# Moving the second half of the gate and up weights to other buffers and another time of loading

### What does this kernel compute?

```python
mp = _adaln(c_prompt, w_ada, b_ada)                      # six vectors per row: silu(c) @ w_ada + b_ada
q, k, v, u, gv = _project(_modulate(yp, mp[0], mp[1]), w_in, pos_p, sgu_ln_g, sgu_ln_b)
mix = concat([_attn_prompt(q, k, v, sinks), _sgu_prompt(u, gv, w_s, b_s)]) @ w_o
yp = layer_norm(ALPHA * yp + mp[2] * mix, ln1_g, ln1_b)  # x1
h2 = _modulate(yp, mp[3], mp[4])
ffn = (silu(h2 @ w_gate) * (h2 @ w_up)) @ w_down         # 1024 -> 2816 -> 1024
yp = layer_norm(ALPHA * yp + mp[5] * ffn, ln2_g, ln2_b)
# and the same for the sample rows, with a cache of keys and values
```

### Which lines change?

The ring of w_ada moves from `RH` to `RX`, exactly onto the first three of six separate buffers for the second half's pieces (gate 0, up 0, gate 1). The x and x1 buffers lie under the other three. The other mixer buffers move from `RX` to `RH`, under `hidT` and the second `h2T`; `vext` gets a place of its own, and three small tables move into `WA`. The three pieces over the ring are issued by GpSimd in period 14, after the last w_ada product; the other three after the last x1 stores, then two pieces of w_down.

```diff
-        wgb = RX.t[:, 0:8 * HFF].rearrange("p (k n) -> p k n", k=8)
-        wub = RX.t[:, 8 * HFF:22528].rearrange("p (k n) -> p k n", k=8)
+        wgb, wub = [], []
+        for f0, f1 in HALF_B:
+            for l_ in (wgb, wub):
+                l_.append(RX.take((f1 - f0) * 1024, BF16).rearrange("p (k n) -> p k n", k=8))
+        RX.at = 0
+        ring = [RX.take(4096, BF16) for _ in range(NSLOT)]
         xinb = [RX.take(D) for _ in range(NXB - 1)]
         x1s = [RX.take(D), RX.take(D)]
-        rt = RX.take(320).rearrange("p (a b) -> p a b", a=4)
-        u_sb = RX.take(512)
...
         RH = Region("RH", 29184)
-        ring = [RH.take(4096, BF16) for _ in range(NSLOT)]
+        hidT = RH.t[:, 0:NF * 384].rearrange("p (f n) -> p f n", f=NF)
+        h2T = [RH.t[:, NF * 384 + s * 3072:NF * 384 + (s + 1) * 3072].rearrange("p (k n) -> p k n", k=8) for s in range(2)]
+        qkb = RH.take(640, BF16)
+        qkT = RH.take(1280, BF16).rearrange("p (s n) -> p s n", s=2)
+        PT = RH.take(2048, BF16)
...
+        RH.at = NF * 384 + 3072
+        gvf = RH.take(512)
+        u_sb = RH.take(512)
+        xn = RH.take(D, BF16)
...
+            def load_piece(dst, w, n, sems):
+                f0, f1 = HALF_B[n]
+                e.dma_start(out=dst[n], in_=w[:, HFF + f0 * 128:HFF + f1 * 128].rearrange("(k p) n -> p k n", p=128)).then_inc(sems[n], 16)
...
+                if p == 14:
+
+                    e.wait_ge(s_adamm, ADA_NO[11])
+                    load_piece(wgb, w_gate, 0, d_wgb)
+                    load_piece(wub, w_up, 0, d_wub)
+                    load_piece(wgb, w_gate, 1, d_wgb)
                 if p == NPOS:
 
                     e.wait_ge(s_zu, NQ)
                     load_down(*WD[0], d_wd[0])
-                if p == NPOS + 1:
-
-                    e.wait_ge(s_wo, NQ)
-                    for n, (f0, f1) in enumerate(HALF_B):
-                        e.dma_start(out=wub[:, :, f0 * 128:f1 * 128],
-                                    in_=w_up[:, HFF + f0 * 128:HFF + f1 * 128].rearrange("(k p) n -> p k n", p=128)).then_inc(d_wub[n], 16)
...
             e.wait_ge(d_x1[0], x1_stored(15)[1])
             e.wait_ge(d_x1[1], x1_stored(16)[1])
-            for n, (f0, f1) in enumerate(HALF_B):
-                e.dma_start(out=wgb[:, :, f0 * 128:f1 * 128],
-                            in_=w_gate[:, HFF + f0 * 128:HFF + f1 * 128].rearrange("(k p) n -> p k n", p=128)).then_inc(d_wgb[n], 16)
+            load_piece(wub, w_up, 1, d_wub)
+            load_piece(wgb, w_gate, 2, d_wgb)
+            load_piece(wub, w_up, 2, d_wub)
+            e.wait_ge(s_wo, NQ)
             for n in (1, 2):
                 load_down(*WD[n], d_wd[n])
...
-                wg, wu, fl = (wga, wua, f) if f < NFH else (wgb, wub, f - NFH)
+                wg, wu, fl, n_ = wga, wua, f, 0
+                if f >= NFH:
+                    n_ = (f - NFH) // 4
+                    wg, wu, fl = wgb[n_], wub[n_], f - NFH - HALF_B[n_][0]
```

More of the change, by code:

```diff
@@ L206, in build_nc @@
         mhalf = sb("mhalf", [128, 1], F32)
-        badaT_sb = sb("badaT_sb", [128, 48], F32)
         siluT = sb("siluT", [128, 8, 17], BF16)
-        posb = sb("posb", [128, 18], F32)
-        invb = sb("invb", [128, 8], F32)
+        vext = sb("vext", [128, 3, 2, 65], BF16)
         st = sb("st", [128, 12], F32)
@@ L253, in build_nc @@
         wsTs_sb = WA.take(1024, BF16).rearrange("p (h t) -> p h t", h=8)
+        badaT_sb = WA.take(48)
+        posb = WA.take(18)
+        invb = WA.take(8)
         RX = Region("RX", 45056)
-        wgb = RX.t[:, 0:8 * HFF].rearrange("p (k n) -> p k n", k=8)
-        wub = RX.t[:, 8 * HFF:22528].rearrange("p (k n) -> p k n", k=8)
+        wgb, wub = [], []
+        for f0, f1 in HALF_B:
+            for l_ in (wgb, wub):
+                l_.append(RX.take((f1 - f0) * 1024, BF16).rearrange("p (k n) -> p k n", k=8))
@@ L259, in build_nc @@
+        RX.at = 0
+        ring = [RX.take(4096, BF16) for _ in range(NSLOT)]
         xinb = [RX.take(D) for _ in range(NXB - 1)]
         x1s = [RX.take(D), RX.take(D)]
-        rt = RX.take(320).rearrange("p (a b) -> p a b", a=4)
-        u_sb = RX.take(512)
[L263 to L272, removed]
-        RH = Region("RH", 29184)
-        ring = [RH.take(4096, BF16) for _ in range(NSLOT)]
+        RH = Region("RH", 29184)
+        hidT = RH.t[:, 0:NF * 384].rearrange("p (f n) -> p f n", f=NF)
+        h2T = [RH.t[:, NF * 384 + s * 3072:NF * 384 + (s + 1) * 3072].rearrange("p (k n) -> p k n", k=8) for s in range(2)]
@@ L277, in build_nc @@
+        qkb = RH.take(640, BF16)
+        qkT = RH.take(1280, BF16).rearrange("p (s n) -> p s n", s=2)
+        PT = RH.take(2048, BF16)
+        mixcat = RH.take(D, BF16)
+        mixcatT = RH.take(D, BF16).rearrange("p (k t) -> p k t", k=8)
+        hT = RH.take(D, BF16).rearrange("p (k t) -> p k t", k=8)
+        gvb = RH.take(512, BF16)
+        rt = RH.take(320).rearrange("p (a b) -> p a b", a=4)
+        assert RH.at <= NF * 384
+        RH.at = NF * 384
         siluTe = RH.take(2048, BF16).rearrange("p (g k t) -> p g k t", g=2, k=8)
@@ L278, in build_nc @@
         identf = RH.take(128)
-        hidT = RH.t[:, 0:NF * 384].rearrange("p (f n) -> p f n", f=NF)
-        h2T = [RH.t[:, NF * 384 + s * 3072:NF * 384 + (s + 1) * 3072].rearrange("p (k n) -> p k n", k=8) for s in range(2)]
+        assert RH.at <= NF * 384 + 3072
+        RH.at = NF * 384 + 3072
+        gvf = RH.take(512)
+        u_sb = RH.take(512)
+        xn = RH.take(D, BF16)
         RR = Region("RR", 12288)
@@ L421, in sync_program @@
             e.dma_start(out=c17_sb, in_=c17).then_inc(d_c17, 16)
-            e.dma_start(out=badaT_sb[:], in_=b_adaT).then_inc(d_bada, 16)
+            e.dma_start(out=badaT_sb, in_=b_adaT).then_inc(d_bada, 16)
             load_x(0)
-            e.dma_start(out=posb[:], in_=posf).then_inc(d_pos, 16)
-            e.dma_start(out=invb[:], in_=invf).then_inc(d_inv, 16)
+            e.dma_start(out=posb, in_=posf).then_inc(d_pos, 16)
+            e.dma_start(out=invb, in_=invf).then_inc(d_inv, 16)
             e.dma_start(out=expsink[:], in_=sinks[0:1, :].broadcast_to([128, 8])).then_inc(d_snk, 16)
@@ L866, in gate_up @@
                 if g == 0 and f >= NFH:
-                    e.wait_ge(d_wub[fl // 4], 16)
-                    e.wait_ge(d_wgb[fl // 4], 16)
+                    e.wait_ge(d_wub[n_], 16)
+                    e.wait_ge(d_wgb[n_], 16)
                 ba = 2 * (f % 2)
@@ L1386, in dve_program @@
             own.done(e.memset(vn, 1.0))
-            e.memset(vext, 1.0).then_inc(s_mem, 1)
+            e.memset(vext[:], 1.0).then_inc(s_mem, 1)
             e.memset(cvb, 1.0).then_inc(s_cm, 1)
@@ L1394, in dve_program @@
                     e.wait_ge(s_trig, 1)
-                own.done(e.tensor_tensor(out=ang, in0=posb[:].unsqueeze(2).broadcast_to([128, 18, 8]),
-                                         in1=invb[:].unsqueeze(1).broadcast_to([128, 18, 8]), op=ALU.mult))
+                own.done(e.tensor_tensor(out=ang, in0=posb.unsqueeze(2).broadcast_to([128, 18, 8]),
+                                         in1=invb.unsqueeze(1).broadcast_to([128, 18, 8]), op=ALU.mult))
                 own.settle()
```

### What did one profiled run look like?

How to read it: one execution, slowest core, us unless ns; L and a number is a source line. 1 busy time by engine, 2 the same in 40 slices (tenths; PEclk the granted TensorE clock), 3 DMA queues, 4 the chain that set the end, 5 groups by cost and what they waited for, 6 DMA issues and landing times.

```text
span 942.6 us, 15235 instructions; the slowest of 8 cores (935.0 to 942.6 us)
## 1 busy us (share of the span) xinstructions
PE 793.0 (84%) x5145; PEld 436.6 (46%) x5145; DVE 420.8 (45%) x861; ACT 338.6 (36%) x588; POOL 241.8 (26%) x349
## 2 busy tenths in 40 slices
PE   0236798988899978691999999999989998999895
PEld 0113344444444434350645564556445544654772
DVE  3212365666565665321436344533453345316415
ACT  2124467787777777420301320132014201310110
POOL 1321256656666555540000000000000000000000
PEclk9997899999999989896999999999999999999998
DMA  9999997731249711499923100400130013001101
GB/s 144 160 199 180 150 160 168 162 103 48 83 97 187 180 52 53 101 190 209 169 46 131 71 1 30 149 25 1 46 134 24 1 45 134 2 1 67 68 1 45
DMA packets 49549, 89.90 MB, mean 95 GB/s; under 512 B 10033, under 2 KB 30225, under 8 KB 49442
## 3 DMA queue, kind: packets, MB, share of 16 engines
q0 software_dynamic: 34144, 37.49, 28.1%
q1 hardware_dynamic: 15330, 51.45, 16.2%
HBM read 108.07 MB, written 20.32 MB: 136 GB/s over the span
## 4 chain that ended last, share of the span: by engine, by line
PE 57%; DMA 13%; DVE 13%; issue 6%; POOL 4%; ACT 3%; SPq 2%; another core or an unknown queue 1%; DVEq 0%; POOLq 0%; ACTq 0%
PE ps L890 17%; PE ps L871 13%; PE ps L875 12%; DMA W<-w_in 5%; PE ps L835 4%; DMA RX<-w_gate 3%; PE ps L690 3%; DVE st L1174 2%; PE ps L740 2%; PE ps L739 1%; PE ps L664 1%; DVE ps L1341 1%; DVE RX L1345 1%; DMA RR<-x1d 1%
## 5 line engine op out<-in xcount | busy, mean ns | idle before, releaser
L1159 ACT ACTIVATE sg<-ps 128x384 f32<-128x384 f32 (+1 forms) x132 | 62.0, 472 | 346.2 <-PE ps L871 346.1
L890 PE MATMUL ps<-W,RH 128*128 128x512 bf16 x748 | 162.4, 379 | 0.0
L1358 DVE TENSOR_TENSOR RH<-sg,ps 128x384 bf16<-128x384 f32 (+1 forms) x132 | 69.4, 531 | 189.3 <-PE ps L875 151.8
L690 PE MATMUL ps<-W,RX 128*128 128x512 bf16 (+1 forms) x552 | 121.7, 372 | 23.0 <-DMA W<-w_in 13.6
L890 PEld LDWEIGHTS ps<-W,RH 128*128 128x128 bf16 x748 | 73.2, 98 | 87.5
L871 PE MATMUL ps<-RH,RX 128*128 128x384 bf16 (+1 forms) x528 | 93.2, 320 | 19.1 <-DMA RX<-w_gate 19.1
L871 PE MATMUL ps<-RH,WA 128*128 128x384 bf16 (+1 forms) x528 | 94.9, 324 | 16.1 <-DVE RH L1358 16.0
L875 PE MATMUL ps<-RH,WA 128*128 128x384 bf16 (+1 forms) x528 | 93.3, 320 | 0.0
L875 PE MATMUL ps<-RH,RX 128*128 128x384 bf16 (+1 forms) x528 | 92.3, 318 | 0.0
L690 PEld LDWEIGHTS ps<-W,RX 128*128 128x128 bf16 x552 | 54.2, 103 | 76.8 <-issue 35.1
L507 POOL TENSOR_SCALAR rsP<-mvP 128x1 f32<-128x1 f32 x17 | 3.8, 221 | 307.2 <-DVE mvP L1176 307.2
(11 more groups left out here) (155 smaller groups left out, 968.3 us busy)
## 6 DMA issues: line engine op xcount, KB each, us to landing
RH<-w_ada POOLq DMA_DIRECT2D x12, 1024.0 KB, 24.8
RR<-x1d SPq DMA_DIRECT2D x24, 512.0 KB, 3.4
x1d<-RX SPq DMA_DIRECT2D x17, 512.0 KB, 4.2
yp<-RR SPq DMA_DIRECT2D x16, 512.0 KB, 2.7
RX<-xp SPq DMA_DIRECT2D x12, 512.0 KB, 7.4
xa<-x1d SPq DMA_DIRECT2D x10, 512.0 KB, 4.5
WA<-w_gate POOLq DMA_DIRECT2D x1, 2816.0 KB, 25.8
WA<-w_up POOLq DMA_DIRECT2D x1, 2816.0 KB, 29.5
```

Of the source, the lines that this page charges most:

```text
L690: ins = e.matmul(out=out[:, 0:w], lhsT=hT[:, k, :], rhs=w_in_sb[:, k, c0:c0 + w], start=(k == 0), stop=(k == 7))
L890: ins = e.matmul(out=bank(b + half), lhsT=hidT[:, f, t * 128:(t + 1) * 128], rhs=wd_sb[:, f, half * 512:(half + 1) * 512], start=(f == 0), ...
L1159: e.activation(out=sg[:, (f % 2) * 384:(f % 2) * 384 + N], in_=bank(2 * (f % 2))[:, 0:N], func=AF.Silu).then_inc(s_si, 1)
L1358: e.tensor_tensor(out=hidT[:, f, 0:N], in0=sg[:, (f % 2) * 384:(f % 2) * 384 + N], in1=bank(2 * (f % 2) + 1)[:, 0:N], op=ALU.mult).then_in ...
```

### How long did it take before?

| what | before |
|---|---|
| median of three runs | 945.16 us |
| profiled execution: its own time, span of its slowest core | 944.17 us, 942.6 us |
| TensorE busy in matmuls | 793.0 us, 84% of the span |
| chain that ended last | PE 57%, DMA 13%, DVE 13%, issue 6%, POOL 4% |
| granted clock, mean of this core | 0.964 |
| DMA busy tenths, slices 12 to 20 (283 to 495 us) | 9 7 1 1 4 9 9 9 2 |
| the chain's store of the last x1 tile | begins 411.07 us, takes 8.07 us |
| first `down` of the first group | begins 476.33 us |

### Faster or slower?

New time over old: 0.9923, so faster.

| | before | after |
|---|---|---|
| median | 945.29 us (five runs) | 938.91 us (935.05 to 939.48, five runs) |
| ratio | 1 | 0.9923, 95% interval 0.9900 to 0.9945 |
| profiled execution: its own time, span of its slowest core | 944.17 us, 942.6 us (core 3) | 938.91 us, 937.4 us (core 1) |

The kernel became 6.4 us faster, about 0.7%. The old wait is gone, but most of what it was worth was not won. Two of the runs told of further down hold one execution each in which one die was slower, at a lower clock; their medians without it are 946.89 for 947.54 us and 944.21 for 944.35, and the ratios leave such executions out.

What follows compares the result with a forecast made beforehand. The prediction held the kernel bound by a transfer, not TensorE, once the second half of the FFN's first group begins. It summed 20.7 - 2.5 - 2, about 16 us, to 929 us, range 922 to 938.

Steps and rivals of the forecast that it cites:

- The wait at f = 11 goes, with its slow matmuls: FFN, first matmuls reading gate's second half: 19.1 us wait for w_gate plus about 1.6 us of slow matmuls go.
- VectorE's wait for the x1 reload will take part: Before f = 11: VectorE's late products let TensorE resume only near 431 us; 5 us less, 2 to 3 us back.
- w_down's last piece comes about 6 us earlier: First down product: 1 MB less ahead of w_down's end, worth about 6 us; a wait of 1 to 3 us may open.
- The mixer pays little for the early loads: Mixer: issuing the early loads costs GpSimd about 3 us once, mostly hidden.
- a way to lose time: Periods 14 to 17: x loads and reloads delayed about 10 us each; w_down holds first down product; about 952 us.

### Why was the prediction wrong?

The prediction was 929 us, 16 us faster; the measured time was 938.91, 6.4 us faster. The main cause of the small gain is that the wait for w_gate was exchanged for one for w_down: TensorE came to the first down product 19.4 us earlier (453.06 for 472.43 us on core 1), but w_down's last piece landed only 7.1 us earlier (470.4 for 477.5; by the medians of the eight cores 21.3 and 10.6 us), and the first group's down stage grew from 28.7 to 40.9 us. With most of w_down's last two loads left out, the change is worth 20.5 us (923.84 us with it, 944.35 without); with w_down whole it is worth 6.4.

Point by point:

- *The wait at f = 11 goes, with its slow matmuls, 20.7 us at most.* Right. From the mixer's last output projection to the first `down`, 19.5 us went by the median of the eight cores. The 20.7 came from the core with the longest wait of all (19.1 us; the eight had 15.5 to 19.1), so it was a microsecond too high for the chip.
- *VectorE's wait for the x1 reload will take part, some 2.5 us after what comes back.* TensorE lost nothing there, on any core. The reload came about 5 us earlier than before on the same core (its statistics began at 420.10 and not 425.23 us, after 1.55 us of idleness and not 7.02), because no weights were in the engines from 396 to 412 us, beside the store ahead of it. That this is the cause is shown by a run with the change's buffers and the three pieces issued at 396 us: VectorE waited 7.57 us for the reload again, and TensorE lost 5.51 us at f = 11 (core 6).
- *w_down's last piece comes about 6 us earlier, at about 474 us, its reader at about 482, so a wait of 1 to 3 us.* This is the step that failed. The landing moved by no less than forecast (7.1 us on core 1, 10.6 by the median of the cores), and about 1 MB did go from the queue ahead of it (8.25 to 7.08 MB behind 412.5 us, core 1). But the reader was left at its old place: 482 us was its time with the old wait in it. Taking the gain into account, the reader is due near 482 - 19 = 463 and waits for 474, which is 11 us; measured were 8.3 to 11.1 us on the eight cores, and about 1.9 us more on core 1 of slower matmuls around the waits (41.6 us for the stage that took 28.5, with 11.1 of waiting). The term was set at 2 us; the first group's down stage grew by 12.2, slow matmuls included.
- *The mixer pays little for the early loads.* Right. The last output projection began at 391.0 us by the cores' median, 392.7 before, and 391.3 with the same buffers and no early loads; the early pieces had landed by 345 us on core 1. The prediction also named a way to lose time, by a slower mixer and a wait for w_down in the first down product together; only the second half of it came.

The sum with the terms as measured is 19.5 - 12.2 = 7.3 us, or 8.1 with the 1.7 us won in the mixer and the 0.9 lost behind the first group, for 6.4 in the timed medians. The kernel before had two limits close together: four of its cores waited 0.3 to 2.7 us for w_down in that same product although they had just lost 15.5 to 17.9 us. Such a row, here of core 2 (line 890 is the down product), is the warning that was overlooked:

```profile
PE ps L890 <- DMA W<-w_down: 2.7, 1, 2.7
```

Why w_down's end moved less than its reader: of the 3.15 MB that were issued early, 1.98 MB had been moved between 396 and 412 us before; afterwards that stretch stood empty (DMA share 0.14 for 0.86, core 1), as every load that was left waited for the last x1 stores. Two runs show that it is this and not the bytes. With the pieces of the new buffers issued at 396 us and none early, the wait for w_gate was gone too, but w_down landed at 477.6 us (core 6), about as before, and the kernel took 947.54 us, no gain (ratio 1.0030, 1.0006 to 1.0053). With the change whole and one load of w_down moved from about 416 to 382 us, the last piece landed at 455.9, the down product ran without a break, and the kernel took 926.37 us (ratio 0.9797, 0.9773 to 0.9820), 18.5 us less than before.

That transfers of unlike queues slow each other is seen in the store of the last x1 tile as well: 7.42 us beside the up pieces, 3.60 us without them (core 1; 7.4 to 8.5 and 2.8 to 4.1 us on the eight cores), and 7.2 to 8.5 us when pieces were issued at 396 us in the new buffers. The Trainium skill says in "Trainium Kernel Development and Optimization", Key Constraints, that DMAs issued from the SP, ACT and POOL queues run on the same 16 DMA engines and interleave; the traces agree, with the 7.42 us of a store issued by SyncE beside loads issued by GpSimd and its 3.60 us without them.

What stays open: with w_down's loads cut, the changed kernel was 15.1 us faster, of which the down stage explains 12.4. The part of the kernel behind the first group, the same instructions throughout, was 2.9 us shorter in that profile, at a granted clock of 1.00 on all cores for 0.98 to 1.00. Whether the cut or chance raised the clock is not shown.

### What carries over to other kernels?

When a wait for a load is taken away, move every later reader forward by the whole gain before looking for the next wait: compare the new time of the reader with the new landing of the last transfer in the queue, not with the old time of the reader. When transfers are pulled forward out of a busy stretch, see what fills their place; if the loads behind them all hang on one late event, the stretch stays empty and the end of the queue hardly moves. The load to pull forward is then the one at the queue's end whose buffer is free earliest, here 9 blocks of w_down, worth 12.5 us more (938.91 to 926.37 us).

### What did the runs show of the hardware that was not expected?

The stretch from the second group's start to the end, the same instructions in the changed kernel and the three built from it, took from 434.9 to 444.9 us on their cores. A single core's span can thus move by more than this change is worth, so the readings above go by medians of eight cores and by timed ratios. The spread goes with the granted clock of that stretch (up to 30 us before the end): the four cores at 0.98 took 442.4 to 444.9 us, those at 0.99 took 438.1 to 441.8, those at 1.00 took 434.9 to 439.9. What lowers the clock on some cores is not shown.
